# Layer 0's front takes one context tile instead of two; the second one's attention, output, norm and scores run as fills of the gather stages

**Profile.** How to read it: one execution, slowest core, us unless ns; L and a number is a source line. 1 busy time by engine, 2 the same in 40 slices (tenths; PEclk the granted TensorE clock), 3 DMA queues, 4 the chain that set the end, 5 groups by cost and what they waited for, 6 DMA issues and landing times.

```text
span 2763.6 us, 21455 instructions
## 1 busy us (share of the span) xinstructions
PE 1477.0 (53%) x6942; PEld 653.3 (24%) x6942; DVE 1527.8 (55%) x3968; ACT 336.2 (12%) x660; POOL 1484.6 (54%) x1546
## 2 busy tenths in 40 slices
PE   7886754445666564446443544369754333333334
PEld 3455411123323341112110111026541000000000
DVE  1328668658754546556665654316375666466442
ACT  1421110112201010110100000015100000000000
POOL 0005566656665556555666666610056666676664
PEclk9997976677777786667666756579977566656666
DMA  9628999998999889999999999940298999999997
GB/s 352 220 76 309 340 406 398 359 335 312 355 400 368 332 332 402 405 404 404 406 368 371 400 408 381 364 152 32 107 371 317 369 369 370 369 375 367 379 374 281
DMA packets 282573, 928.49 MB, mean 336 GB/s; under 512 B 27600, under 2 KB 28384, under 8 KB 282208
## 3 DMA queue, kind: packets, MB, share of 16 engines
q0 software_dynamic: 221184, 805.40, 75.7%
q1 hardware_dynamic: 61280, 121.73, 12.0%
HBM read 925.98 MB, written 1.05 MB: 335 GB/s over the span
## 4 chain that ended last, share of the span: by engine, by line
PE 21%; DVE 20%; POOL 19%; DMA 14%; issue 13%; another core or an unknown queue 9%; ACT 2%; SPq 1%; POOLq 0%; DVEq 0%; ACTq 0%
POOL RING L609 19%; DMA RING<-in_p_v,IDV 10%; DVE RING L693 9%; PE wk L1365 5%; PE acc L1165 5%; PE wk L1227 3%; DMA RING<-in_p_u,IDX 3%; PE wk L1350 2%; PE wk L1151 1%; DVE TI L682 1%; DVE TV L679 1%; DVE STM L860 1%; PE wk L1309 1%; PE acc L1267 1%
## 5 line engine op out<-in xcount | busy, mean ns | idle before, releaser
L693 DVE SCALAR_TENSOR_TENSOR RING<-RING,acc 128x1024 f32<-128x1024 f32 x768 | 911.9, 1219 | 431.1 <-DMA RING<-in_p_u,IDX 320.8
L1165 PE MATMUL acc<-RING,ST 128*32 128x512 f32 x3072 | 633.5, 950 | 956.9 <-DMA RING<-in_p_v,IDV 680.6
L609 POOL DMA_INDIRECT RING<-in_p_u,IDX x768 | 746.7, 972 | 683.4 <-DVE WG L957 403.4
L609 POOL DMA_INDIRECT RING<-in_p_v,IDV x768 | 736.3, 959 | 577.3 <-issue 207.3
L1165 PEld LDWEIGHTS acc<-RING,ST 128*32 128x32 f32 x3072 | 123.2, 147 | 1370.4 <-issue 1360.9
L1365 PE MATMUL wk<-HT,WR 128*128 128x256 f32 x768 | 200.8, 418 | 51.5 <-issue 31.4
L1365 PEld LDWEIGHTS wk<-HT,WR 128*128 128x128 f32 x768 | 160.6, 212 | 96.6 <-issue 71.4
L1397 PE MATMUL wk<-SELW,WE 128*128 128x512 f32 x96 | 79.1, 917 | 106.8 <-DVE WE L714 66.4
L1227 PE MATMUL wk<-WR,HT 128*128 128x512 f32 x256 | 119.3, 624 | 6.1 <-DMA WR<-in_o_w_in 3.9
L1124 ACT ACTIVATE GA<-A 128x16 f32<-128x16 f32 x48 | 10.3, 215 | 681.2 <-DVE RING L693 365.4
L679 DVE MAX8 TV<-SCR 128x8 f32<-128x128 f32 x192 | 41.9, 281 | 83.4 <-ACT SCR L1115 53.8
(11 more groups left out here) (177 smaller groups left out, 1555.6 us busy)
## 6 DMA issues: line engine op xcount, KB each, us to landing
WR<-in_ada_w SPq DMA_DIRECT2D x31, 1024.0 KB
WR<-in_p_w_q SPq DMA_DIRECT2D x24, 1024.0 KB
RING<-in_ada_w SPq DMA_DIRECT2D x17, 1024.0 KB, 13.7
WR<-in_o_w_in SPq DMA_DIRECT2D x14, 1024.0 KB
RING<-in_p_u,IDX POOLq DMA_INDIRECT x768
RING<-in_p_v,IDV POOLq DMA_INDIRECT x768
WR<-in_e_w_in SPq DMA_DIRECT2D x8, 1024.0 KB
WR<-in_e_w_out SPq DMA_DIRECT2D x7, 1024.0 KB
```

What stands on the lines that cost most here:

```text
L609: pool.indirect_dma_start(out=ring[:, n % NU, :], out_offset=None, in_=tables[table], in_offset=bass.IndirectOffsetOnAxis(ap=rows, axis=0) ...
L693: nc.vector.scalar_tensor_tensor(out=U[:, s % NU, :], in0=U[:, s % NU, :], scalar=1.0, in1=acc[:, 1, :], op0=ALU.mult, op1=ALU.mult, accum ...
L1165: ins = nc.tensor.matmul(acc[32 * g:32 * g + 32, 0, hf * 512:hf * 512 + 512], ST[:, c % 2, s, :], V[:, s % NV, hf * 512:hf * 512 + 512], s ...
```

**Starting point.**

| what | value |
|---|---|
| median of three runs | 2764.07 us (2758.79 to 2769.66) |
| profiled execution | 2765.44 us, its span 2763.6 us |
| TensorE busy | 1477.0 us, 53% |
| VectorE busy | 1527.8 us, 55% |
| GpSimd busy | 1484.6 us, 54% |
| ScalarE busy | 336.2 us, 12% |
| all transfers | 928.49 MB, mean 336 GB/s |
| gathers among them | 805.40 MB in 1536 issues, 75.7% of the span on 16 DMA engines |
| first gather issued | at 219.7 us |
| stretch without gathers between the layers | within 1850 to 1950 us |

**Reference program.**

```python
def peer_chunk(xc):                        # 128 tokens, 1024 wide
    q = (xc @ w_q).reshape(128, 8, 256)
    s1 = einsum('chd,nd->chn', q[..., :128], keys1)
    s2 = einsum('chd,nd->chn', q[..., 128:], keys2)
    v1, i1 = top_k(s1, 16); v2, i2 = top_k(s2, 16)
    cand = (v1[..., :, None] + v2[..., None, :]).reshape(128, 8, 256)
    sv, si = top_k(cand, 16)
    idx = i1[si // 16] * 128 + i2[si % 16]
    u = u_tab[idx]
    a = gelu(einsum('chkd,cd->chk', u, xc))
    return einsum('chk,chkd->cd', softmax(sv) * a, v_tab[idx])

for i in range(2):
    # layer 0: [pooling | global attention] and an output projection, for latents and context
    # layer 1: windowed attention with a sink, for latents alone
    x = x + g1 * y_lat
    h2 = modulate(rmsnorm(x), sh2, sc2)
    if i == 0:
        ctx = ctx + cg1 * y_ctx
        h2c = modulate(rmsnorm(ctx), csh2, csc2)
        ctx = ctx + cg2 * peer(h2c)
    x = x + g2 * peer(h2)
return rmsnorm(x) * final_g
```

**Change tried.** ALONE = (True, False): layer 0 takes its first context tile alone, layer 1 is built as before. The attention of tile 3 (units 6 to 11) moves into stages 1 to 9 of tile 2's gathers, its output projection to stages 10 to 13, norm to 14 to 16, scores to 17 to 22. The weight blocks of the output projection and of the scores are loaded once for each of the two tiles instead of once for both, apart from the blocks of heads 6 and 7, which stay in their slots (KEPT). One more weight slot lies in rows of BC until the latents' input projection. From the latents' input projection on, the fills come up to 7 stages later. HEAD_FIRST is False, so a choice still takes two heads at a time; the top-k code is rewritten for that switch without another order of operations. The diff, cut to what matters:

```diff
+YSLOT = WSLOTS + len(EARLY_ROWS)
+XSLOT = YSLOT + 1
+ALONE = (True, False)
+HEAD_FIRST = False
 def front0():
     ctx = (2, 3)
+    first = (2,) if ALONE[0] else ctx
...
-    s += att_close(0, CTX, 0, 12, {2: [("ada", 0, 9)], 3: [("adaT", 0, 8)], 4: [("adaD", 0, 8), ("adaT", 0, 9)], 5: [("adaD", 0, 9)],
-                                   8: [("bc", 0, CTX, G1)]})
-    s += [("out", 0, ctx, 0), ("outD", 0, ctx, 0), ("out", 0, ctx, 1), ("outD", 0, ctx, 1), ("normA", 0, 2, 2), ("normA", 0, 2, 3),
-          ("ada", 0, 10), ("ada", 0, 11), ("normB", 0, 2, 2), ("normB", 0, 2, 3), ("hT", 0, 2, ctx),
+    s += att_close(0, CTX, 0, 6 * len(first), {2: [("ada", 0, 9)], 3: [("adaT", 0, 8)], 4: [("adaD", 0, 8), ("adaT", 0, 9)],
+                                               5: [("adaD", 0, 9), ("bc", 0, CTX, G1)]})
+    s += [("out", 0, first, 0), ("outD", 0, first, 0), ("out", 0, first, 1), ("outD", 0, first, 1), *[("normA", 0, 2, t) for t in first],
+          ("ada", 0, 10), ("ada", 0, 11), *[("normB", 0, 2, t) for t in first], ("hT", 0, 2, first),
           ("adaT", 0, 10), ("adaT", 0, 11)]
-    return s + first_choice(0, ctx, [("adaD", 0, 10), ("adaD", 0, 11)])
+    return s + first_choice(0, first, [("adaD", 0, 10), ("adaD", 0, 11)])
...
 def fills0():
...
-    put(f, 4, ("score", 0, ctx, (6, 7)))
-    choose(f, 0, 2, 2, (6, 7, 8, 9, 10))
-    choose(f, 0, 2, 3, (11, 12, 13, 14, 15))
-    choose(f, 0, 3, 0, (16, 17, 18, 19, 20))
-    choose(f, 0, 3, 1, (21, 22, 23, 24, 25))
-    choose(f, 0, 3, 2, (28, 30, 32, 33, 34))
-    choose(f, 0, 3, 3, (36, 38, 39, 40, 41))
+    if ALONE[0]:
+        late = 7
+        first, second = (2,), (3,)
+        att_wide(f, 0, CTX, 1, 6, 12)
+        put(f, 4, ("score", 0, first, (4, 5)))
+        put(f, 7, ("score", 0, first, (6, 7)))
+        choose(f, 0, 2, (4, 5), (8, 9, 10, 11, 12))
+        out_blocks(f, 0, second, 10)
+        put(f, 14, ("normA", 0, 2, 3))
+        put(f, 15, ("normB", 0, 2, 3))
+        put(f, 16, ("hT", 0, 2, second))
+        choose(f, 0, 2, (6, 7), (14, 15, 16, 17, 18))
+        for heads, n in zip(((6, 7), (0, 1), (2, 3), (4, 5)), (17, 18, 20, 22)):
+            put(f, n, ("score", 0, second, heads))
+        choose(f, 0, 3, (0, 1), (20, 21, 22, 23, 24))
+        choose(f, 0, 3, (2, 3), (30, 31, 32, 33, 34))
+        choose(f, 0, 3, (4, 5), (35, 36, 37, 39, 40))
+        choose(f, 0, 3, (6, 7), (41, 42, 43, 44, 45))
...
     for n, c in zip((7, 9, 12), (2, 0, 1)):
-        put(f, n, ("in", 0, c, lat))
+        put(f, late + n, ("in", 0, c, lat))
...
-    att_wide(f, 0, LAT, 28, 12)
-    out_blocks(f, 0, lat, 43)
+    att_wide(f, 0, LAT, late + 28, 0, 12)
+    out_blocks(f, 0, lat, late + 43)
...
-    for h, n in zip(range(0, PH, 2), (51, 54, 58, 62)):
+    for h, n in zip(range(0, PH, 2), (58, 60, 63, 66) if late else (51, 54, 58, 62)):
         put(f, n, ("score", 0, lat, (h, h + 1)))
-    choose(f, 0, 0, 0, (53, 54, 55, 56, 57))
-    choose(f, 0, 0, 1, (58, 59, 60, 61, 62))
+    if late:
+        choose(f, 0, 0, (0, 1), (59, 60, 61, 62, 63))
+        choose(f, 0, 0, (2, 3), (64, 65, 66, 67, 68))
...
-def wide(l, st):
-    return (l, st) == (0, LAT)
+def wide(l, st, i):
+    return (l, st) == (0, LAT) or (ALONE[l] and units(l)[i][0] == 1)
...
+KEPT = {}
+for _l, _first, _second in ((0, (2,), (3,)), (1, (0,), (1,))):
+    if ALONE[_l]:
+        KEPT["score", _l, _second, (6, 7)] = ("score", _l, _first, (6, 7))
+LAST_USE = {first: last for last, first in KEPT.items()}
...
 def block_slots():
...
         else:
-            slot, turn = turn % WSLOTS, turn + 1
+            last = AT[LAST_USE.get(name[:-1], name[:-1])]
+            more = [YSLOT] * (ALONE[0] and last < late) + [XSLOT] * (ALONE[1] and AT[name[:-1]] >= end)
+            slot = min((*range(WSLOTS), *more), key=lambda s: idle[s])
+            idle[slot] = (last, i)
...
-              for rows in ((H[:, 0, :], SCR[:, 1024:2048], RING[:, 0, :], RING[:, 1, :]), (H[:, 0, :], SCR[:, 0:1024]))]
+              for rows in ((H[:, 0, :], SCR[:, 1024:2048], RING[:, 0, :], H[:, 0, :] if ALONE[0] else RING[:, 1, :]),
+                           (H[:, 0, :], SCR[:, 3072:4096] if ALONE[1] else SCR[:, 0:1024]))]
```

More of the change, by code:

```diff
@@ L73, in att_close, with att_wide, choices, choice @@
     return s + [("attC", l, st, n - 1), ("attV", l, st, n - 1)]
[L76 to L87, removed]
+def att_wide(f, l, st, start, lo, hi):
+    for i in range(lo, hi):
+        n = start + i - lo
+        f.setdefault(n + 3, []).append(("attV", l, st, i))
+        f.setdefault(n + 2, []).extend([("attR", l, st, i), ("attB", l, st, i), ("attC", l, st, i)])
+        f.setdefault(n + 1, []).append(("attM", l, st, i))
+        f.setdefault(n, []).append(("attA", l, st, i))
+def choices(l, tile):
+    pairs = [(h, h + 1) for h in range(0, PH, 2)]
+    return [(0,), (1,)] + pairs[1:] if HEAD_FIRST and tile == ORDER[l][0] else pairs
+def choice(l, tile, h):
+    return ("topk", l, tile, next(heads for heads in choices(l, tile) if h in heads))
+def choose(f, l, tile, heads, steps):
+    for n, item in zip(steps, [("topk", l, tile, heads, p) for p in range(3)] + [("ixT", l, tile, heads), ("ixD", l, tile, heads)]):
         f.setdefault(n, []).append(item)
@@ L118, in first_choice, with next_choices @@
     t = ORDER[l][0]
-    return [("score", l, tiles, (0, 1)), ("xin", l, t), ("topk", l, t, 0, 0), ("topk", l, t, 0, 1), ("topk", l, t, 0, 2), *then,
-            ("score", l, tiles, (2, 3))]
+    heads = choices(l, t)[0]
+    s = [("score", l, tiles, heads), ("xin", l, t), *[("topk", l, t, heads, p) for p in range(3)]]
+    return s + [("score", l, tiles, (1,))] * HEAD_FIRST + [*then, ("score", l, tiles, (2, 3))]
+def next_choices(f, l, t):
+    heads = choices(l, t)
+    put(f, 0, ("ixT", l, t, heads[0]))
+    put(f, 1, ("ixD", l, t, heads[0]))
+    if HEAD_FIRST:
+        put(f, 0, ("topk", l, t, (1,), 0), ("topk", l, t, (1,), 1))
+        put(f, 1, ("topk", l, t, (1,), 2))
+        put(f, 2, ("ixT", l, t, (1,)))
+        put(f, 3, ("ixD", l, t, (1,)))
+        choose(f, l, t, (2, 3), (2, 3, 4, 5, 6))
+    else:
+        choose(f, l, t, (2, 3), (0, 1, 2, 3, 4))
 def front0():
     ctx = (2, 3)
+    first = (2,) if ALONE[0] else ctx
     s = [("prep",), ("ada", 0, 0), ("ada", 0, 1), ("adaT", 0, 0), ("adaD", 0, 0)]
@@ L174, in fills0 @@
-    put(f, 25, ("tqk", 0, 1, "q"), ("tqk", 0, 1, "k"))
-    put(f, 27, ("bc", 0, LAT, G1))
-    att_wide(f, 0, LAT, 28, 12)
-    out_blocks(f, 0, lat, 43)
-    put(f, 48, ("normA", 0, 2, 0), ("normA", 0, 2, 1))
-    put(f, 49, ("normB", 0, 2, 0), ("normB", 0, 2, 1))
-    put(f, 50, ("hT", 0, 2, lat))
-    for h, n in zip(range(0, PH, 2), (51, 54, 58, 62)):
+        put(f, late + n, ("in", 0, c, lat))
+    for tile, n in zip(lat, (14, 19)):
+        for part in range(3):
+            put(f, late + n + part, ("rope", 0, tile, "qk", part))
@@ L220, in front1 @@
-    return s + first_choice(1, lat)
+    lat, second = (0, 1), (1,)
+    first = (0,) if ALONE[1] else lat
+    s = [("normA", 1, 1, 1), ("normB", 1, 1, 1), ("hT", 1, 1, second), ("in", 1, 2, second),
+         ("rope", 1, 1, "k", 1), ("rope", 1, 1, "k", 2)]
+    if ALONE[1]:
+        s += [("tqk", 1, 1, "k")] + att_close(1, LAT, 0, 8, {})
+    else:
+        s += [("in", 1, 0, second), ("tqk", 1, 1, "k")]
+        s += att_close(1, LAT, 0, 16, {0: [("in", 1, 1, second)], 2: [("rope", 1, 1, "q", 1)], 3: [("rope", 1, 1, "q", 2)], 4: [("tqk", 1, 1, "q")]})
@@ L223, in fills1 @@
+    s += [("out", 1, first, 0), ("outD", 1, first, 0), ("out", 1, first, 1), ("outD", 1, first, 1),
+          *[("normA", 1, 2, t) for t in first], *[("normB", 1, 2, t) for t in first], ("hT", 1, 2, first)]
+    return s + first_choice(1, first, [("in", 1, 0, second), ("in", 1, 1, second)] if ALONE[1] else [])
 def fills1():
-    lat = (0, 1)
+    first, second = (0,), (1,)
     f = {}
-    put(f, 0, ("ixT", 1, 0, 0), ("score", 1, lat, (4, 5)))
-    put(f, 1, ("ixD", 1, 0, 0))
-    put(f, 4, ("score", 1, lat, (6, 7)))
+    next_choices(f, 1, 0)
@@ L229, in fills1 @@
     put(f, 7, ("bc", 1, LAT, G2))
[L230 to L236, removed]
+    if ALONE[1]:
+        put(f, 4, ("rope", 1, 1, "q", 1), ("rope", 1, 1, "q", 2))
+        put(f, 5, ("tqk", 1, 1, "q"), ("score", 1, first, (4, 5)))
+        choose(f, 1, 0, (4, 5), (8, 9, 10, 11, 12))
+        put(f, 9, ("score", 1, first, (6, 7)))
+        att_wide(f, 1, LAT, 6, 8, 16)
+        choose(f, 1, 0, (6, 7), (14, 15, 16, 17, 18))
+        out_blocks(f, 1, second, 17)
+        put(f, 21, ("normA", 1, 2, 1))
+        put(f, 22, ("normB", 1, 2, 1))
+        put(f, 23, ("hT", 1, 2, second))
+        for heads, n in zip(((6, 7), (0, 1), (2, 3), (4, 5)), (24, 25, 27, 29)):
+            put(f, n, ("score", 1, second, heads))
+        choose(f, 1, 1, (0, 1), (26, 27, 28, 29, 30))
+        choose(f, 1, 1, (2, 3), (33, 34, 35, 36, 37))
+        choose(f, 1, 1, (4, 5), (40, 41, 42, 43, 44))
+        choose(f, 1, 1, (6, 7), (45, 46, 47, 48, 49))
+    else:
```

(98 more changed lines are left out.)

139 lines of the change are left out of this document (77 added, 62 removed).

**Forecast.** Bound by the chain through TensorE up to the first gather, then mostly by the DMA engines. 35 us gained, less 21 for weight blocks and 2 for tile 3's units: 12 us gained, 2752 us, range 2724 to 2786 us.

**After the run.** New time over old: 1.0064, so slower.

The changed kernel is slower: 2785.14 us against 2765.31 us (medians of 18 runs each), a ratio of 1.0064 with a 95% interval of 1.0047 to 1.0080. By the ratio that is about 18 us; the two medians alone lie 19.8 us apart.

The account below looks back on a forecast made before the run.

Parts of the forecast that it names:

- The front: Chain through TensorE up to the first gather at 219.7 us: shorter work there brings that gather about 35 us earlier, near 185.
- Everything behind it follows the gathers: From the first gather to the end: all later work follows the gathers, so their 35 us lead is the gross gain.
- The additional weight blocks, 21 us: Ten more blocks, 10.5 MB: 26 us at 408 GB/s, about a fifth falling into the unfilled start, leaving 21 us lost.
- 2 us for the second context tile's work among the gathers: Tile 3's units among the gathers hold up v sums and rings; 2 us net lost, since attention is short here.
- The rival that the prediction named: Added fills and latents' work, squeezed against tile 0's first choice, stall rings 30 us or more: 2782 us; slower by over 0.5%: 0.15.

**Why the prediction was wrong.**

The prediction was 2752 us, 12 us gained, with 2724 to 2786 us as its range; the change cost 18 us. The median lies within the range, the direction is wrong. The main cause is a weight pair kept in its slots (a slot is a buffer for one weight block of 1 MB): the two blocks for heads 6 and 7 of the scores, loaded for the first context tile and held until the second one's scores. The prediction's sum had no term for it. With that pair loaded a second time instead, 2.1 MB more, the kernel took 0.9962 of before (0.9946 to 0.9979) where the change took 1.0064 (1.0047 to 1.0080). That is 28 us, and it turns the loss into a gain of 10 us.

- **The front: right in sum.** The prediction took 13 us off attention, 13.9 off the output projection, 5 off update, norm and transposes and 3 off the first score, 35 us in all. The traces show 12.8, 13.7, 4.6 and 6.5 us; the first score was mis-sized. The first gather was issued 38.5 us earlier, at 181.2 us.
- **"Everything behind it follows the gathers": wrong.** This step made 35 us at the first gather into 35 us of gross gain at the end. The lead still stood at 35.3 us after 16 gather stages (a stage fetches four u and four v rows for each token of a tile), and 12 stages on it had become a lag of 18.6 us. Some 26 us of it went from stage 16 to 20, at the kept pair. That pair holds two of three slots from stage 7 to 17, a fourth slot ends at stage 14, and so the four blocks of two input projections of the latents came one by one through the slot that was left. TensorE stood 11.76 and 9.69 us for them with the sums of v rows behind it; GpSimd waited 17.70 and 10.27 us for free v rows, and the DMA engines fell to 154 GB/s for 10 us. With the pair loaded again TensorE waited for none of these blocks, and stages 16 to 20 took 49.6 us in place of 74.0. The kernel before, with nothing changed but all six input projection blocks of the latents sent through one slot, became slower by 1.15%, 32 us, with waits of 11.54 to 18.83 us of the same kind. The Trainium skill, DMA: Bandwidth & Descriptors, section Rules for kernel authors, advises to issue a DMA early and to wait for it late. These traces agree: a block asked for when its slot came free made TensorE wait 9.69 to 11.76 us, and with free slots the same blocks made it wait for nothing.
- **The additional weight blocks, 21 us: mis-sized.** The prediction counted them as bytes on full DMA engines. Ten of these blocks loaded to a quarter, 7.9 MB less, took the ratio from 1.0064 to 1.0054 only; with the pair loaded again, twelve blocks at a quarter changed nothing that the intervals show (0.9963 against 0.9962, each within 0.002). The 28 us above were a matter of slots and not of bytes.
- **2 us for the second context tile's work among the gathers: mis-sized.** Without its six attention units the ratio fell from 1.0064 to 1.0014, and with the pair loaded again from 0.9962 to 0.9935 (0.9906 to 0.9963): 14 and 7 us, the lower figure with intervals that overlap. What its scores cost stands below.
- **The rival that the prediction named: its time came out by luck.** It had the latents' work squeezed against the first choice of experts for latent tile 0, for 2782 us. From stage 32 to 64, where that would show, the changed kernel takes 406.2 us and the one before 415.5. The stall came in stages 16 to 28, first of all at a weight slot.

The diff held what was needed: the list of kept blocks and the rule that deals out the slots stood in it. The prediction counted the blocks and didn't ask which slot each one finds free.

What stays open: with the pair loaded again the gathers start 40 us earlier than before and the kernel ends only 10 us earlier. That this lies near the 12 us of the prediction is luck, as its terms don't add up to it. In the profiled execution the lead is still 36.2 us at stage 20; at stage 28 it is a lag of 2.1 us, and at stage 64 a lead of 15.8 us. So the loss falls into stages 20 to 28, which take 128 us where they took 90 before. In the first four of them TensorE works on the second context tile's scores and the latents' last input projection, and GpSimd waits 34.0 us for v rows. With these scores spread over more stages the eight stages took 108 us, but stages 28 to 64 then took 456 us (463 with the additional blocks at a quarter too), against 439 to 450 in the change itself and in every run of it with the scores not spread. So much of what spreading gained was paid back behind it, and the time stayed where the pair loaded again alone had it: 0.9968 with the scores spread, 0.9956 (0.9936 to 0.9977) with the additional blocks at a quarter too. The attention explains some 7 us of the other 30. Of the rest the runs show the place, not the cause; that the latents' fills come up to 7 stages later was not tried alone.

**What to carry to other kernels.**

When buffers are dealt out by a table, a buffer that is kept to save a transfer has to be priced by what the other transfers must then do with fewer: 2.1 MB saved cost 28 us here. Work out for every block that is loaded which slot it finds and when that slot was last used; two blocks in a row in one slot are an exposed transfer for the engine that works in order, and for everything that stands behind it. And a lead in the front is a gain only as far as the next place that isn't bound by the front: follow it stage by stage before it is counted.

**What the runs showed of the hardware.**

A wait costs more than its length. In the changed kernel the first 16 matmuls of an input projection took 7.25 us at a granted clock of 0.98 (372 to 379 us, near the 2.4 GHz level). The other 16 took 9.68 us after 11.76 us without work, at a mean of 0.74, so part of it at the 1.2 GHz level: 2.4 us more. At the second wait, of 9.69 us, it was 9.60 us against 7.03, 2.6 us more. The Trainium skill, TensorE: Matmul & The Clock Gate, section Why this matters for your kernels, names a long wait for a DMA between matmuls as a way back to the lower clock. The trace agrees.

TensorE sometimes gets its matmuls one at a time. The timeline of the kernel with the kept pair loaded again (start us, us, engine, line, operation, and in brackets the idle time ahead of it with what ended it) shows it in a score that takes 17.3 us, 411.97 to 429.29, where other scores of the same size take 7.38 us. The DMA share is 1.03 to 1.04 meanwhile. The gaps of 0.3 to 2.6 us are put down to "issue": the profile shows nothing that the engine waited for.

```profile
...
411.97 5.09 PE L1475 MATMUL wk<-HT,WR 128*128 128x128 f32 x30 [2.63 <-issue]
417.49 0.37 PE L1475 MATMUL wk<-HT,WR 128*128 128x128 f32 x1 [0.43 <-issue]
419.58 0.27 PE L1475 MATMUL wk<-HT,WR 128*128 128x128 f32 x1 [1.72 <-issue]
420.99 0.27 PE L1475 MATMUL wk<-HT,WR 128*128 128x128 f32 x1 [1.14 <-issue]
422.41 0.37 PE L1475 MATMUL wk<-HT,WR 128*128 128x128 f32 x1 [1.16 <-issue]
423.12 6.17 PE L1475 MATMUL wk<-HT,WR 128*128 128x128 f32 x30 [0.33 <-issue]
...
```

The changed kernel has such a stretch at 515 us, the kernel before one at about 280 us. What causes it was not tested.
